# Two branch merges moved among the solve's fills as split tiles, with the gate columns reordered

## The diff under test

The gate columns are projected in the order forget, retention, RWKV. The weights `p_fox` and `p_ret` become tiles 17 and 21 of a row of 25, are split as the others, and their merges run as fills (`early_merge`), on split copies of the branch outputs (`y_high`, `y_low`). Only the RWKV merge stays behind the solve, in float32. The third gates are scaled and put through Tanh a quarter at a time. VectorE's products of the early merges stand in the solve. Four output-weight loads wait for other events, since the buffers of the high parts are in use for longer. Besides, one split is moved in the first block's lora stage, and in the second block a tile's split, a copy and the cuts of two pieces.

```diff
-SLOT1 = [n % 4 for n in range(23)] + [3, 0, 1] + [5, 4, 3, 2]
+FOX_TILE, RET_TILE = 17, 21
+N_TILES = 25
+SLOT1 = [n % 4 for n in range(N_TILES)] + [1] + [5, 4, 3, 2]
-GATE_ORDER = [8, 9, 10, 11, 4, 5, 6, 7, 0, 1, 2, 3]
+GATE_ORDER = [4, 5, 6, 7, 0, 1, 2, 3, 8, 9, 10, 11]
+TILE_OF = [n for n in range(N_TILES) if n not in (FOX_TILE, RET_TILE)]
+GATE_AT = [8, 9, 10, 11, 4, 5, 6, 7, 0, 1, 2, 3]
...
@@ loads
-                for q, free in ((0, g_full.after(l, 22)), (1, g_full.after(l, 23)), (3, g_full.after(l, 23)), (2, mg.after(l, 4))):
+                for q, free in ((0, g_full.after(l, 22)), (1, g_full.after(l, 23)), (3, g_full.after(l, 21)), (2, g_full.after(l, 22))):
...
@@ TensorE
+            def early_merge(l, tile_, f2):
+                i = (FOX_TILE, RET_TILE).index(tile_)
+                b = BRANCHES[i]
+                if f2 == 0:
+                    pe.wait_ge(*rt_msk.after(l, 3 + i))
+                if i == 0:
+                    pe.wait_ge(*g_out.after(l, 14 + f2))
+                elif f2 == 0:
+                    pe.wait_ge(*mg_out.after(l, 4))
+                else:
+                    pe.wait_ge(*g_out.after(l, 17 + f2))
+                w = [v[:].rearrange("p k n -> p (k n)").rearrange("p (k n) -> p k n", k=2) for v in split_operands(tile_)]
+                for f in range(2):
+                    c = (2 * f2 + f) * P
+                    for k in range(2):
+                        for j, (a, y) in enumerate(passes([v[:, k, c:c + P] for v in w], (y_high[b][:, k, :], y_low[b][:, k, :]))):
+                            last = mm(bank[merge_bank(4 * i + f2)][:, f * S:(f + 1) * S], a, y,
+                                      start=k == 0 and j == 0, stop=k == 1 and j == 2)
+                last.then_inc(mg.sem, 1)
...
                 rt_state(l, 2)
-                merge(l, 0, (0,))
+                fill(l, 48, 49)
                 rt_output(l, 1)
-                merge(l, 0, range(1, 4))
-                merge(l, 1, range(3))
+                fill(l, 49, 55)
                 y_transposes(l, 2, w_y, y_ready, 2, y_tp, bank[4])
-                merge(l, 1, (3,))
+                fill(l, 55, 56)
                 merge(l, 2)
                 project(l)
...
@@ ScalarE
                 output_copied(0)
-                group(l, 22)
+                group(l, 20)
                 output_copied(1)
+                last_tanh(l, 0)
+                group(l, 21)
                 out_high(l, 0, 0)
                 out_high(l, 0, 1)
-                gate_tanh(l, 2)
+                y_copy(l, 1, y_tp, yT[:, 2], bank[4], y_T, 0.5)
+                group(l, 22)
+                for q in range(1, 4):
+                    last_tanh(l, q)
                 out_high(l, 1)
-                y_copy(l, 1, y_tp, yT[:, 2], bank[4], y_T, 0.5)
...
@@ ScalarE, second block
-                next_high(l, 4)
                 act.wait_ge(*b_out.after(l, 4))
                 gate_sigmoid(l, 512)
                 turned(l, 0, 256, qs)
+                next_high(l, 4)
...
-                copy(2)
                 exps(6)
                 exps(7)
+                copy(2)
...
@@ VectorE
                     half_split(l, 17 + v, 0)
+                    if v == 2:
+                        merged(1)
+                        merged(2)
                     dve.wait_ge(*rt_q.after(l, v))
...
                     half_split(l, 17 + v, 1)
+                    if v == 1:
+                        merged(0)
+                    elif v == 2:
+                        merged(3)
+                    elif v == 3:
+                        dve.wait_ge(*y_T.after(l, 4))
+                        tt(y_low[0][:], yT[:, 0], y_high[0][:].bitcast(F32), ALU.subtract).then_inc(rt_msk.sem, 1)
+                for n in range(4, 8):
+                    merged(n)
...
+                half_split(l, RET_TILE + 2, 0)
                 state_step(1)
+                half_split(l, RET_TILE + 2, 1)
                 centred(0)
                 state_step(2)
                 variance(0)
-                merged(0)
-                third_gates()
+                third_gate(0)
+                half_split(l, RET_TILE + 3, 0)
                 centred(1)
+                half_split(l, RET_TILE + 3, 1)
                 variance(1)
-                merged(1)
                 normed(0)
                 finished(0)
-                merged(2)
-                merged(3)
                 normed(1)
                 finished(1)
```

More of the change, by code:

```diff
@@ L260, in build @@
         in_low = [nc.alloc_sbuf_tensor_at(f"in_low{i}", [P, KT, 256], F32R, offset=ring_at + 8192 * i) for i in range(4)]
+        mix_high_3 = ctx.enter_context(nc.sbuf_tensor("mix_high3", [P, 2, S], F32R))
         wo_high = [nc.alloc_sbuf_tensor_at(f"out_high{q}", [P, 2, D], F32R, offset=o)
                    for q, o in enumerate((scratch_at + 4 * 12288, scratch_at, scratch_at + 4 * 7168, yT_at))]
-        wo_low = [nc.alloc_sbuf_tensor_at(f"out_low{q}", [P, 2, D], F32R, offset=ring_at + 8192 * SLOT1[26 + q]) for q in range(4)]
+        wo_low = [nc.alloc_sbuf_tensor_at(f"out_low{q}", [P, 2, D], F32R, offset=ring_at + 8192 * SLOT1[N_TILES + 1 + q]) for q in range(4)]
         mT_high = nc.alloc_sbuf_tensor_at("merged_high", [P, KT, S], F32R, offset=scratch_at + 4 * 5120)
@@ L274, in build, with merge_bank @@
         a_split = [split(f"act_split{b}", scratch_at + 4 * at_, 512) for b, at_ in enumerate((8192, 10752))]
+        y_high = [nc.alloc_sbuf_tensor_at("ret_high", [P, 2, S], F32R, offset=yT_at + 4 * 512 * 3), mix_high_3]
+        y_low = [nc.alloc_sbuf_tensor_at(f"{n}_low", [P, 2, S], F32R, offset=yT_at + 4 * 512 * b) for b, n in enumerate(("ret", "fox"))]
+        def merge_bank(n):
+            return (n + 1) % 4 if n < 4 else n - 4 if n < 8 else (n - 9) % 4
         def passes(a, b):
@@ L314, in build @@
         norms = Norm()
-        in_hi = sig("in_high_done", 23)
+        in_hi = sig("in_high_done", N_TILES)
         in_hi2 = goes_on(in_hi, G2)
-        in_lo = sig("in_low_done", 23)
+        in_lo = sig("in_low_done", N_TILES)
         in_lo2 = goes_on(in_lo, G2)
@@ L347, in build @@
         y_tp = sig("y_tp", 2)
-        y_T = sig("y_T", 3)
+        y_T = sig("y_T", 5)
         fox_x = sig("fox_x", 1)
@@ L400, in build @@
         rt_at = sig("rt_at", 2)
-        rt_msk = sig("rt_msk", 2)
+        rt_msk = sig("rt_msk", 4)
         rt_p = sig("rt_p", 5)
@@ L430, in build @@
         wo = sig("wo_block", KT)
-        gt_n = sig("gates_scaled", 6)
-        gt = sig("gates_tanh", 3)
+        gt_n = sig("gates_scaled", 8)
+        gt = sig("gates_tanh", 6)
         w_hi = [sig(f"{n}_high", FF_IT) for n in ("gate", "up", "down")]
@@ L548, in build @@
         mix_high = [nc.alloc_sbuf_tensor_at(f"mix_high{q}", [P, 2, S], F32R, offset=yT_at + 4 * 512 * (q + 1)) for q in range(3)]
-        mix_high.append(ctx.enter_context(nc.sbuf_tensor("mix_high3", [P, 2, S], F32R)))
+        mix_high.append(mix_high_3)
         mix_low = [nc.alloc_sbuf_tensor_at(f"mix_low{q}", [P, 2, S], F32R, offset=arena_at + 4 * (D_IN2 * NT + 512 * q)) for q in range(3)]
@@ L554, in build @@
         o2_low = [nc.alloc_sbuf_tensor_at(f"out2_low{q}", [P, 2, D], F32R, offset=ring_at + 8192 * SLOT2[G2 + q]) for q in range(4)]
-        m_tmp = scratch[:, 4096:5120].rearrange("p (b c) -> p b c", b=2)
         stats = sb("stats", [P, 128])
@@ L591, in _, with tile_done @@
                 ll = slice(l, l + 1)
-                for n in range(len(IN_STARTS)):
-                    free = [g_full.after(l, n - 3)] if n >= 4 else [ffn_before(l, n)] if l else []
+                def tile_done(n):
+                    if n in (FOX_TILE, RET_TILE):
+                        return mg.after(l, 4 if n == FOX_TILE else 8)
+                    return g_full.after(l, TILE_OF.index(n) + 1)
+                for n in range(N_TILES):
+                    free = [tile_done(n - 4)] if n >= 4 else [ffn_before(l, n)] if l else []
                     if l == 0 and n == 0:
@@ L605, in _ @@
                     else:
-                        load(ring_in, free, SLOT1[n], ring[:, SLOT1[n], :], tile(w_in[ll, n]))
+                        source = w_in[ll, TILE_OF.index(n)] if n in TILE_OF else p_all[ll, BRANCHES[(FOX_TILE, RET_TILE).index(n)]]
+                        load(ring_in, free, SLOT1[n], ring[:, SLOT1[n], :], tile(source))
                     if n == 1:
@@ L614, in _ @@
                         sp.dma_start(w_mu, mu[ll].broadcast_to([P, 1024])).then_inc(mu_in.sem, 16)
-                for i, b in enumerate(BRANCHES):
-                    s = SLOT1[23 + i]
-                    load(ring_in, [g_full.after(l, 20 + i)], s, ring[:, s, :], tile(p_all[ll, b]))
-                for q, free in ((0, g_full.after(l, 22)), (1, g_full.after(l, 23)), (3, g_full.after(l, 23)), (2, mg.after(l, 4))):
-                    s = SLOT1[26 + q]
+                s = SLOT1[N_TILES]
+                load(ring_in, [tile_done(RET_TILE)], s, ring[:, s, :], tile(p_all[ll, BRANCHES[2]]))
```

(100 more changed lines are left out.)

## The computation

```python
proj = h @ w_in[l]                      # h: RMS norm of x
ret_c, fox_c, rwkv_c, gate_c = split(proj)
y_ret = retention(ret_c); y_fox = forgetting_attention(fox_c); y_rwkv = rwkv7(rwkv_c)
gates = sigmoid(gate_c)                 # three gates of 1024
merged = gates[0] * (y_ret @ p_ret) + gates[1] * (y_fox @ p_fox) + gates[2] * (y_rwkv @ p_rwkv)
x = x + merged @ w_out[l]
g, u = split(rmsnorm(x) @ w_gate_up[l])
x = x + (silu(g) * u) @ w_down[l]
```

## The kernel as it stood

| | |
|---|---|
| time, median of 3 | 1116.43 us (1115.65 to 1116.57) |
| the profiled execution's own time, its span | 1117.36 us, 1115.6 us |
| TensorE matmul / weight load | busy 1102.7 us (99%) / 976.4 us (88%) |
| VectorE / ScalarE / GpSimd | busy 813.3 us (73%) / 574.7 us (52%) / 85.4 us (8%) |
| granted TensorE clock | 0.999 of full speed |
| chain that ended last | TensorE 85%, issue 8%, VectorE 3%, ScalarE 2% |
| loads of `w_out` | 16 of 1 MB, 4.8 us median from issue to landing |

### Its profile

The page is one execution under the profiler, slowest core; times in us unless marked ns, Lnnn a source line. Parts: engine busy times, 40 slices in busy tenths (PEclk is TensorE's granted clock), DMA queues, the critical chain, the costliest instruction groups (busy, mean ns, idle before and its releaser), DMA issues.

```text
span 1115.6 us, 21109 instructions
## 1 busy us (share of the span) xinstructions
PE 1102.7 (99%) x8842; PEld 976.4 (88%) x8842; DVE 813.3 (73%) x1184; ACT 574.7 (52%) x858; POOL 85.4 (8%) x67
## 2 busy tenths in 40 slices
PE   9999999999999999999999999999999999999997
PEld 7889998999999998799998989999898778877786
DVE  6888655968666676888655968667677778877776
ACT  6465434454444445466444354444446676756763
POOL 1003100200000001112101200000000110002000
PEclk9999999999999999999999999999999999999999
DMA  9652335455445345443344455535345435353331
GB/s 359 238 208 104 127 115 190 152 226 227 161 179 226 144 158 215 153 150 114 115 148 163 145 227 226 207 137 221 150 150 193 155 137 197 118 200 146 114 114 38
DMA packets 29792, 188.23 MB, mean 169 GB/s; under 512 B 3537, under 2 KB 6353, under 8 KB 8337
## 3 DMA queue, kind: packets, MB, share of 16 engines
q1 hardware_dynamic: 26096, 175.63, 42.1%
q10 hardware_dynamic: 3232, 8.68, 2.1%
q0 software_dynamic: 384, 2.79, 0.6%
HBM read 181.84 MB, written 5.24 MB: 168 GB/s over the span
## 4 chain that ended last, share of the span: by engine, by line
PE 85%; issue 8%; DVE 3%; ACT 2%; DVEq 1%; DMA 1%; POOL 1%; POOLq 0%; ACTq 0%
PE bank L712 15%; PE bank L772 13%; PE bank L1188 13%; PE bank L1206 10%; PE bank L1189 7%; PE bank L1165 4%; PE bank L1147 4%; PE bank L1191 2%; PE bank L864 2%; PE bank L700 2%; PE bank L1331 1%; PE bank L880 1%; PE bank L903 1%; PE bank L727 1%; DVE in_low L2046 1%
## 5 line engine op out<-in xcount | busy, mean ns | idle before, releaser
L712 PE MATMUL bank<-in_high,h_parts 128*128 128x512 f32 x544 | 177.2, 396 | 0.8 <-DVE in_low L2046 0.8
L772 PE MATMUL bank<-h_parts,in_high 128*128 128x256 f32 x768 | 144.9, 289 | 0.0
L712 PE MATMUL bank<-in_low,h_parts 128*128 128x512 f32 x336 | 131.5, 391 | 0.0
L712 PEld LDWEIGHTS bank<-in_high,h_parts 128*128 128x128 f32 x544 | 102.1, 188 | 25.0 <-issue 2.7
L772 PEld LDWEIGHTS bank<-h_parts,in_high 128*128 128x128 f32 x768 | 119.1, 191 | 3.2 <-issue 1.4
L1206 PEld LDWEIGHTS bank<-act_split,down_split 128*128 128x128 f32 x960 | 117.8, 191 | 0.9
L1206 PE MATMUL bank<-act_split,down_split 128*128 128x256 f32 x960 | 118.1, 283 | 0.0
L1188 PE MATMUL bank<-h_parts,up_split 128*128 128x512 f32 x308 | 110.7, 398 | 0.0
L1188 PE MATMUL bank<-h_parts,gate_split 128*128 128x512 f32 x308 | 110.4, 396 | 0.2
L772 PE MATMUL bank<-h_parts,in_low 128*128 128x256 f32 x384 | 108.4, 282 | 0.0
L1510 ACT ACTIVATE in_high<-ring 128x2048 fp32r<-128x2048 f32 x46 | 87.6, 1909 | 29.8 <-PE bank L712 28.1
(11 more groups left out here) (384 smaller groups left out, 2409.0 us busy)
## 6 DMA issues: line engine op xcount, KB each, us to landing
ring<-w_in_dram SPq DMA_DIRECT2D x70, 1024.0 KB, 4.9
ring<-w_gate_up_dram SPq DMA_DIRECT2D x44, 1024.0 KB, 7.7
ring<-w_down_dram SPq DMA_DIRECT2D x22, 1024.0 KB, 4.8
ring<-w_out_dram SPq DMA_DIRECT2D x16, 1024.0 KB, 4.8
ring<-p_all_dram SPq DMA_DIRECT2D x6, 1024.0 KB, 4.8
x_kept<-scratch ACTq DMA_DIRECT2D x4, 1024.0 KB, 3.9
ring<-w_in_dram SPq DMA_DIRECT2D x4, 512.0 KB, 7.2
scratch<-x_kept ACTq DMA_DIRECT2D x2, 1024.0 KB, 5.6
```

The source lines that it names most:

```text
L712: last = mm(bank[(n - n % 2 + t) % 4][:], a, b, start=c == 0 and i == 0, stop=c == KT - 1 and i == 2)
L772: last = mm(bank[g % 4][:, half * 256:(half + 1) * 256], a, b, start=k == 0 and i == 0, stop=k == KT - 1 and i == 2)
```

## Timing with the edit

The kernel now needs 0.89% more time.

The changed kernel takes 1126.53 us (1126.23 to 1126.69), against 1116.43 us before: a ratio of 1.0089, 95% interval 1.0075 to 1.0102. It is 10.1 us slower, and the forecast was 3 us faster. The profiled execution took 1126.69 us, with a span of 1124.9 us.

A forecast was written before the change was run, and what follows sets the result against it. TensorE was taken to bound the changed stretch; 4.5 us off by early merges, 1.5 off in the second block and 3.5 back in waits made some 2.5 to 3 us faster: 1113.4 us, range 1110.0 to 1116.8.

The forecast's parts named there:

- the output weights would load late: Before each layer's last (RWKV) merge: ScalarE's transposed copy stands behind the first output-weight load, holding that merge 0.5 to 1.3 us.
- its way to the other side: At the first projection: late output weights hold it too, by 2 us more in each layer, giving 1117.5 us.
- The split merges' saving: On TensorE: early merges of 6.0 or 5.8 us replace float32 merges of 7.04 us, giving back 4 to 5 us.
- the state step: VectorE before the second output: a half-split pushes the last state step to near 189.75, about 1 us of waiting per layer.
- 1 us of the merges' gain: Over both layers' merges: 4.5 us off through early merges, 3.5 us back through added waits.
- The second block: Moving tile 7's split behind the transposed copies, and the moved pieces, were to take 1.5 us off.
- two listed waits of 1.6 and 0.6 us: Waits in the second block before the change, of which its moves were to remove part, taken as 1.5 us.

## Looking back

### Why the prediction was wrong

**The main cause, which the prediction left out of its sum.** ScalarE runs its instructions in order. The second output-weight block's buffer comes free only when the last gate tile is done. The first and second block's loads wait for the same events as before, not for others; but the last gate tile is now done at 202.03 us in place of 186.87 us, since the early merges stand among the fills. The queue holds the fourth and the third block's loads behind the second's. The three are issued between 202.0 and 203.4 us, and the third lands last, at about 211.9 us. ScalarE's copy of that third block stands ahead of its copy of the merged result (the high part), whose input had been ready at 208.5 us. TensorE waited 4.69 us for it in the first layer and 4.82 us in the second. Its granted clock then was 0.50 for some 5.6 and 3.4 us, and the two projections took 4.4 us longer: 13.9 us in all. With nothing but ScalarE's order changed, so that the merged result is split ahead of the third block, the kernel took 1113.09 us in place of 1126.53 us. With ScalarE's order left and the third block loaded ahead of the second (and the fourth first), it took 1116.38 us. Both show that neither the first block nor GpSimd set the wait.

The Trainium skill, in "Perfetto Trace Analysis", under "Tensor Engine Instruction (MATMUL, LD_WEIGHTS)", calls ScalarE, VectorE and GpSimd strictly FIFO; the trace agrees, with the merged result's copy 5.2 us behind its input while ScalarE stood idle for 3.02 us of it.

**The step that failed.** The prediction saw that the output weights would load late and charged it once, for the first block, at 0.5 to 1.3 us per layer. It did not follow the queue to the second and third blocks, nor ScalarE's program past the copy of the transposed branch output. So its sum put a wait ahead of the projection with `w_out` at nothing. It had the right place in its way to the other side, "the late output weights also hold the first projection", at 2 us a layer and 1117.5 us in all. That was the mechanism, by way of another block; its size was 4.69 and 4.82 us in the two layers, and the low clock another 2.75 and 1.6 us.

**The split merges' saving was about right, and nearly all of it went back.** Half a merge, 24 split matmuls, took 3.06 us, so one takes 6.1 us against 7.04 us for the float32 merge, or 3.7 us over four of them. From the start of the fills to the end of the last merge TensorE was busy 1.85 and 2.29 us less in the two layers, 4.1 us in all; the forecast was 4 to 5 us. The first layer before and after (the stretch, its length and, behind the comma, TensorE's busy time; then its weight loads, VectorE, ScalarE and GpSimd, the granted clock, the DMA share and GB/s):

```profile
81.06:210.77 129.71, 129.71 (x1777) 121.14 (x1777) 88.03 (x166) 58.56 (x86) 27.44 (x19) 1.00 0.39 139
80.49:210.47 129.98, 127.86 (x1806) 120.35 (x1806) 92.01 (x171) 60.80 (x90) 26.93 (x19) 1.00 0.36 128
```

But it waited there 3.8 us where it had not waited before (both layers: total us, times, longest):

```profile
PE bank L1189 <- ACT yT L1609: 2.3, 2, 1.3
PE bank L1165 <- DVE kept L2501: 0.8, 2, 0.4
PE bank L817 <- DVE in_low L2097: 0.7, 2, 0.4
```

The first is the last merge, which waits for the copy of the transposed branch output, and that copy stood behind the first block's load: 1.3 and 1.1 us, forecast 0.5 to 1.3. With that copy put first as well, the merge started 1.3 us earlier. The second is the state step, which ended 0.7 us later than before, at 189.25 us (forecast 189.75), and held TensorE for 0.4 us per layer, forecast about 1. The third is the low part of a tile for the fills, which the forecast did not have. The prediction kept 1 us of the merges' gain; measured from the stage ahead of the fills to the end of the last merge, about 0.1 us was left.

**A term that the sum left out.** The first block did gain 1.2 us up to the end of its merges (0.3 us in the first layer; 0.85 us in the second, counted from the end of the first projection), but 1.0 us of that was there before the fills began. It goes with the split that was moved in the first block's lora stage: TensorE's waits for that low part in the kernel before, 0.6 and 0.2 us, are gone in the changed one. No run moved that split alone, so this is read from the traces.

**The second block was taken too small.** The forecast was 1.5 us, out of two listed waits of 1.6 and 0.6 us; the spans show 3.4 us. Over the whole second block TensorE's listed waits fell from 5.4 to 2.0 us. Undoing the block's moves cost 2.3 us, and the wait of 1.6 us, the larger of the two, was 0.2 us even then: the moves were not what removed most of it.

**A match by luck.** With the pause gone the kernel took 1113.09 us, next to the forecast of 1113.4 us. The terms do not match: the merges gave about 0.1 us in place of 1, the lora split 1.0 us in place of nothing, and the second block more than its 1.5 us.

### What to carry to other kernels

When a change keeps a buffer in use for longer, follow every load that needs it to its landing, in queue order, and then go through the program of the engine that consumes it: whatever stands behind that copy is as late as the load, ready or not. Put what the next stage needs ahead of copies of weights that are needed later; here moving one copy behind two others, whose input was ready sooner, turned 10.1 us of loss into 3.3 us of gain. And where an earlier stage runs into the next late transfer, its gain comes back as a wait: a merge that started 1.3 us earlier gave a projection that waited 1.1 us. And an unchanged busy time is no sign of unchanged work: here 4.1 us of saved matmuls and 4.4 us of low clock cancelled.

### What the runs showed of the hardware

TensorE stood still for 4.69 us, and the granted clock fell from 1.00 to 0.50 in that pause (its mean there is 0.87). It stayed at 0.50 for some 5.6 us of the matmuls that followed, which cost 2.75 us more than the pause itself; behind the pause of 4.82 us it was some 3.4 us, at a cost of 1.6 us. With the loads reordered, pauses of 1.4 and 1.7 us at the same place left the clock at 1.00. The Trainium skill, "TensorE: Matmul & The Clock Gate", under "What's actually happening", says that the throttled state is the default and activity releases it; the fall from 1.00 to 0.50 at the longer pauses and the rise under the projection's matmuls agree.

A block of 1 MB alone in the queue landed 4.86 us after its issue. Between 202.0 and 203.4 us the other three were issued, with the next weights behind them; the DMA then moved 420 GB/s with a share of 1.00, and ScalarE waited for the second block until 206.97 us and for the third, last of the three, until 211.90 us. The third's buffer had been free with the first's, at 195.87 us, but its load stood behind the second's wait in the order of the program. In the run that loaded it ahead of the second, it was there when ScalarE came to it: the copies of both blocks ran in one go, 3.71 us.
